# A hybrid trunk layer on eight cores: attention in steps of both maps, with convolution work between them

**Profile.** One profiled execution on the slowest core, in us unless ns is written; L12 is line 12 of the kernel. 1 busy time (PEld: TensorE's weight loads), 2 busy tenths in 40 slices (PEclk: granted clock), 3 DMA queues, 4 the chain that ended last, 5 costly groups with the idle time before them and its releaser, 6 DMA issues.

```text
span 1053.3 us, 16638 instructions; the slowest of 8 cores (1048.8 to 1053.3 us)
## 1 busy us (share of the span) xinstructions
PE 907.8 (86%) x5638; PEld 484.4 (46%) x5732; DVE 345.6 (33%) x645; ACT 460.3 (44%) x944; POOL 74.5 (7%) x96
## 2 busy tenths in 40 slices
PE   1258999999999998779988888488999999999995
PEld 0123655555544653345544444244436555554455
DVE  2013322122103446735534443715552222210306
ACT  3116411111125556653399999348662111112332
POOL 1100000000000034440000000000000000000000
PEclk8588999999999989979999999689999999999998
DMA  9990286974801194154420000091206660542103
GB/s 171 167 212 25 38 133 111 154 127 77 145 1 40 32 161 119 70 109 72 81 41 2 2 2 2 1 153 33 56 1 110 101 110 14 97 73 38 51 31 120
DMA packets 21825, 81.18 MB, mean 77 GB/s; under 512 B 4336, under 2 KB 7792, under 8 KB 14960
## 3 DMA queue, kind: packets, MB, share of 16 engines
q0 software_dynamic: 11136, 62.98, 36.1%
q1 hardware_dynamic: 10608, 17.13, 4.8%
HBM read 132.60 MB, written 10.49 MB: 136 GB/s over the span
## 4 chain that ended last, share of the span: by engine, by line
PE 66%; ACT 13%; issue 7%; DMA 7%; DVE 5%; ACTq 0%; another core or an unknown queue 0%; DVEq 0%; POOL 0%; SPq 0%; POOLq 0%
PE ps L463 19%; PE ps L418 15%; PE ps L426 15%; ACT R L897 7%; PE ps L584 5%; DMA xTs<-xT 4%; DMA ring<-up 3%; PE ps L530 2%; PE ps L632 2%; ACT R L700 2%; DVE SC L969 1%; PE ps L551 1%; PE ps L382 1%; PE ps L399 1%; PE ps L594 1%
## 5 line engine op out<-in xcount | busy, mean ns | idle before, releaser
L463 PE MATMUL ps<-R,ring 128*128 128x512 bf16 (+1 forms) x1233 | 237.6, 346 | 2.1 <-DVE acoef L926 1.3
L418 PE MATMUL ps<-R,ring 128*128 128x512 bf16 (+1 forms) x1026 | 215.2, 347 | 14.1 <-ACT R L700 6.6
L426 PE MATMUL ps<-R,ring 128*128 128x512 bf16 (+1 forms) x1046 | 213.2, 346 | 0.5
L709 ACT ACTIVATE SC<-ps 128x512 f32<-128x512 f32 (+1 forms) x132 | 69.3, 525 | 278.6 <-PE ps L418 270.3
L976 DVE TENSOR_TENSOR R<-ps,SC 128x512 bf16<-128x512 f32 (+1 forms) x132 | 79.5, 602 | 295.4 <-PE ps L426 258.9
L463 PEld LDWEIGHTS ps<-R,ring 128*128 128x128 bf16 x1248 | 122.8, 99 | 106.1 <-issue 3.3
L418 PEld LDWEIGHTS ps<-R,ring 128*128 128x128 bf16 x1056 | 103.3, 99 | 103.8 <-issue 21.7
L426 PEld LDWEIGHTS ps<-R,ring 128*128 128x128 bf16 x1056 | 103.9, 99 | 88.9 <-issue 3.8
L897 ACT ACTIVATE R<-ps,small 128x256 bf16<-128x256 f32 (+1 forms) x336 | 137.9, 629 | 1.2 <-DVE SC L1089 0.6
L632 PE MATMUL ps<-R 128*128 128x129 bf16 x800 | 80.2, 221 | 37.8 <-ACT R L897 25.7
L738 ACT ACTIVATE SC<-ps 128x512 bf16<-128x512 f32 (+1 forms) x72 | 37.8, 526 | 143.7 <-PE ps L463 119.4
(11 more groups left out here) (105 smaller groups left out, 540.6 us busy)
## 6 DMA issues: line engine op xcount, KB each, us to landing
ring<-up POOLq DMA_DIRECT2D x22, 1024.0 KB, 16.2
ring<-wmod POOLq DMA_DIRECT2D x18, 1024.0 KB, 12.7
ring<-dn POOLq DMA_DIRECT2D x8, 1408.0 KB, 13.2
yT<-xTs SPq DMA_DIRECT2D x16, 256.0 KB, 2.0
ring<-wc POOLq DMA_DIRECT2D x4, 768.0 KB, 18.3
vout<-R SPq DMA_DIRECT2D x10, 256.0 KB, 2.0
xTs<-xT SPq DMA_DIRECT2D x8, 256.0 KB, 6.7
xTs<-xT SPq DMA_DIRECT2D x2, 1024.0 KB, 26.4
```

What stands on the lines that cost most here:

```text
L418: mm = e.matmul(bank(q % 3, NB[b]), lhsT=w[:, k, 128 * mm_:128 * mm_ + 128], rhs=uB[b][:, k, :], start=(k == 0), stop=(k == 7))
L426: mm = e.matmul(bank(3 + q % 3, NB[b]), lhsT=w[:, k, 256 + 128 * mm_:256 + 128 * mm_ + 128], rhs=uB[b][:, k, :], start=(k == 0), stop=(k = ...
L463: mm = e.matmul(bank(g % 3, NB[b]), lhsT=w[:, k, col:col + 128], rhs=rhs[b][:, k, :], start=(k == 0), stop=(k == nk - 1))
L709: e.activation(out=sil[:, q % 2, 0:NB[b]], in_=bank(q % 3, NB[b]), func=AF.Silu).then_inc(AC.sem, AC("silu", s, q))
```

**Timings so far.**

| | us |
|---|---|
| median of 3 runs | 1057.24 (1055.8 to 1077.03) |
| the profiled execution | 1055.77, its span 1053.3 (core 4, the slowest) |
| spans of the cores | 1048.8 to 1053.3 |
| PE busy | 907.8 |
| ACT busy | 460.3 |
| DVE busy | 345.6 |
| convolution, first to last product | 469.4 to 523.6 |
| attention, first score to modulation products | 524.3 to 682.7 |
| first product of the output projection | 689.8 |

**Computes.**

```python
def block(qblk):
    s = jnp.einsum('bqhid,bkhid->bhiqk', qblk, k).astype(jnp.float32) * scale
    p = jax.nn.softmax(s, axis=-1)
    pd = (p[:, :, 0] - lam * p[:, :, 1]).astype(v.dtype)
    return jnp.einsum('bhqk,bkhe->bqhe', pd, v)
...
o = rmsnorm(o, subln_g) * (1.0 - lambda_init)
conv_out = bg * short_conv(cg * xc, conv_w)
out = jnp.concatenate([o.reshape(N, T, A), conv_out], axis=-1) @ w_o
```

**Change tried.** Attention is done in 104 steps instead of 208 iterations. A step takes both maps of one query block and one chunk of keys: two score products that follow each other, the first over rows 0 to 63, the second over rows 64 to 127 (instead of all 128 with zeros), into two neighbouring banks (0 and 1, or 2 and 3, in turn); one exponential of 1024 columns over both banks where one mask column serves (the cached chunks and the chunks of the other 512-token block, 8 of 12), two of 2 x 256 where it doesn't (4 of 12), one of 2 x 256 for the small block; and eight (four) products with the values into banks 4 to 6. Scores are issued one step ahead. The small block's units (two steps) come after the units of block 0 instead of at the end; block 1 comes last.

Only the convolution's groups 0 and 1 are done before attention. The 18 units of groups 2 and 3 are cut in parts (3, 3 and 2 of their 8 products, or 4 and 4 for 256 columns) and stand in 48 of the steps between scores and values, through bank 7; their copies all go to ACT (`conv_evac`), one at the end of each unit, and the rest to DVE, one piece a step. The modulation products stand in steps 84 to 87. The turns use bank 7 too. The accumulators of a unit are copied by three DVE instructions of up to 387 columns (two for a small unit), and the next unit's value products wait for them bank by bank; there is one set of banks instead of two. The last unit's turn comes after the sixth block of the output projection, and the ninth block waits for it. The working buffers move to other places in SBUF.

```diff
+NJ0 = 2
+PARTS = ([3, 3, 2], [4, 4])
...
-        PT = bf(R2, 12344, 13112).rearrange("p (i t) -> p i t", i=3)
+        PT = bf(R2, 12344, 13880).rearrange("p (i t) -> p i t", i=3)
...
+        zbs = [SC[:, 0:1280], SC[:, 3840:5120], SC[:, 0:1280], SC[:, 0:1280]]
+        y = SC[:, 1280:2560]
+        bgS = SC[:, 2560:3840]
+        OcA = SC[:, 3840:4872].rearrange("p (m t e) -> p m t e", m=2, t=4)
+        OcB = ring[:, 4096:5128].bitcast(F32).rearrange("p (m t e) -> p m t e", m=2, t=2)
+        o_t = SC[:, 4872:5384].rearrange("p (t e) -> p t e", t=4)
+        t1_t = SC[:, 5384:5896].rearrange("p (t e) -> p t e", t=4)
...
-        iters = []
-        for h in range(4):
-            for qb in range(2):
-                for m in range(2):
-                    for ci in range(12):
-                        if ci < 8:
-                            chunk = (128 * ci, ci, [ci * 4 + 2 * qb, ci * 4 + 2 * qb + 1])
-                        else:
-                            chunk = (1280 + 128 * (ci - 8), 10 + ci - 8, [32 + ci - 8])
-                        iters.append((h, m, 512 * qb, 512, 4, ci, 12, 2 * h + qb, chunk))
-        for h in range(4):
-            for m in range(2):
-                for ci in range(2):
-                    iters.append((h, m, 1024, 256, 2, ci, 2, 8 + h, (1024 + 128 * ci, 8 + ci, [36])))
-        NI = len(iters)
-        SBANKS = [0, 1, 7]
+        aunits = [(b, h) for h in range(4) for b in (0, 2)] + [(1, h) for h in range(4)]
+        steps, ends = [], {}
+        for un, (b, h) in enumerate(aunits):
+            for ci in range(12 if b < 2 else 2):
+                if b == 2:
+                    steps.append((un, b, h, ci, 2, 1024 + 128 * ci, 8 + ci, [36]))
+                elif ci >= 8:
+                    steps.append((un, b, h, ci, 12, 1280 + 128 * (ci - 8), 10 + ci - 8, [32 + ci - 8]))
+                elif ci // 4 == b:
+                    steps.append((un, b, h, ci, 12, 128 * ci, ci, [ci * 4 + 2 * b, ci * 4 + 2 * b + 1]))
+                else:
+                    steps.append((un, b, h, ci, 12, 128 * ci, ci, [ci * 4 + 2 * b]))
+            ends[un] = len(steps) - 1
+        NS = len(steps)
+        LAST = len(aunits) - 1
+        close_at, anorm_at, norm_at, turn_due = {}, {}, {}, {}
+        for un, (b, h) in enumerate(aunits):
+            n0 = ends[un] + (0 if un == LAST else 7 if b == 2 else 2)
+            close_at[n0] = un
+            anorm_at[n0 + 5] = un
+            norm_at[n0 + 6] = un
+            turn_due[un] = n0 + 8
+        cvparts = {512: PARTS[0], 256: PARTS[1]}
+        tasks, task_at, cv_end, turn_at = [], {}, {}, {}
+        n, wait_turns = 0, [un for un in range(LAST)]
+        todo = list(range(9 * NJ0, 36))
+        mods = [0, 1, 2, 3]
+        while todo or mods or wait_turns:
+            if wait_turns and turn_due[wait_turns[0]] <= n:
+                un = wait_turns.pop(0)
+                turn_at[n] = un
+                n += 2
+            elif todo:
+                u_, k0 = todo.pop(0), 0
+                for p in cvparts[NB[u_ % 3]]:
+                    task_at[n] = ("conv", u_, k0, k0 + p)
+                    k0 += p
+                    n += 1
+                cv_end[n - 1] = u_
+                n += 1
+            elif mods and not (wait_turns and turn_due[wait_turns[0]] <= n + 4):
+                for i in mods:
+                    task_at[n] = ("mod", i, 0, 0)
+                    n += 1
+                mods = []
+                n += 1
+            else:
+                n += 1
+        NT2 = max([NS] + [k + 1 for k in task_at] + [k + 1 for k in turn_at])
...
+                    if g == 8 and s == 1:
+                        e.wait_ge(DV.sem, DV["mixa", LAST])
...
+                    if s == 1 and g == 5:
+                        bank7_free()
+                        turn(LAST)
+                        bank7[:] = [DV, ("mixa", LAST)]
...
-                h, m, q0, nq, nt, ci, nch, un, (kc0, vt, bcols) = iters[n]
-                if n >= 3:
-                    e.wait_ge(AC.sem, AC["exp", n - 3])
-                e.matmul(bank(SBANKS[n % 3], nq), lhsT=KT[:, h, kc0:kc0 + 128], rhs=QT[m][:, h, q0:q0 + nq],
-                         start=True, stop=True).then_inc(MM.sem, MM("s", n))
+                un, b, h, ci, nch, kc0, vt, bcols = steps[n]
+                if n >= 2:
+                    e.wait_ge(AC.sem, AC["exp", n - 2])
+                for m in range(2):
+                    dst = bank(2 * (n % 2) + m, NB[b])
+                    lo, hi = BLK[b]
+                    r0 = 64 * m
+                    mm = e.matmul(dst, lhsT=KT[r0:r0 + 64, h, kc0:kc0 + 128], rhs=QT[m][r0:r0 + 64, h, lo:hi], start=True, stop=True,
+                                  skip_group_check=True)
+                mm.then_inc(MM.sem, MM("s", n))
+
+            def pv(n):
+                un, b, h, ci, nch, kc0, vt, bcols = steps[n]
+                nt = NB[b] // 128
+                e.wait_ge(AC.sem, AC["exp", n])
+                for i in range(2 * nt):
+                    m, t_ = i // nt, i % nt
+                    if ci == 0 and i % 3 == 0 and un > 0 and i // 3 < (3 if aunits[un - 1][0] < 2 else 2):
+                        e.wait_ge(DV.sem, DV["oc", un - 1, i // 3])
+                    mm = e.matmul(bank(4 + i // 3, 129, 129 * (i % 3)), lhsT=PT[:, n % 3, NB[b] * m + 128 * t_:NB[b] * m + 128 * t_ + 128],
+                                  rhs=Vaug[:, vt, h, 0:129], start=(ci == 0 and i % 3 == 0), stop=(ci == nch - 1),
+                                  skip_group_check=True)
+                mm.then_inc(MM.sem, MM("pv", n))
...
+                for n in range(NT2):
+                    if n + 1 < NS:
+                        emit_s(n + 1)
+                    if n in task_at:
+                        what, i, k0, k1 = task_at[n]
+                        if what == "conv":
+                            if k0 == 0:
+                                bank7_free()
+                            conv_part(i, k0, k1)
+                            if k1 == 8:
+                                bank7[:] = [AC, ("cv", i)]
+                        else:
+                            if i == 0:
+                                bank7_free()
+                            mod(2, i, i + 1)
+                            bank7[:] = [DV, ("modT", 2)]
+                    if n in turn_at:
+                        bank7_free()
+                        turn(turn_at[n])
+                        bank7[:] = [DV, ("mixa", turn_at[n])]
+                    if n < NS:
+                        pv(n)
+                e.wait_ge(AC.sem, AC["exp", NS - 1])
...
+            def conv_evac(u_):
+                j, typ, b = u_ // 9, u_ % 9 // 3, u_ % 3
+                lo, hi = BLK[b]
+                e.wait_ge(MM.sem, MM["cv", u_])
+                if typ == 0:
+                    e.wait_ge(DV.sem, DV["edge", j - 1])
+                else:
+                    e.wait_ge(DV.sem, DV["conv", j - 1, b])
+                e.activation(out=(zbs[j], y, bgS)[typ][:, lo:hi], in_=bank(7, hi - lo), func=AF.Copy).then_inc(AC.sem, AC("cv", u_))
...
+            def exp_step(n):
+                un, b, h, ci, nch, kc0, vt, bcols = steps[n]
+                e.wait_ge(MM.sem, MM["s", n])
+                if n >= 3:
+                    e.wait_ge(MM.sem, MM["pv", n - 3])
+                if b == 2:
+                    src = ps[:, 1024 * (n % 2):1024 * (n % 2) + 1024].rearrange("p (m t) -> p m t", m=2)[:, :, 0:256]
+                    ex = e.activation(out=PT[:, n % 3, 0:512].rearrange("p (m t) -> p m t", m=2), in_=src, func=AF.Exp,
+                                      bias=biasAll[:, 36:37], scale=0.125)
+                elif len(bcols) == 1:
+                    ex = e.activation(out=PT[:, n % 3, :], in_=ps[:, 1024 * (n % 2):1024 * (n % 2) + 1024], func=AF.Exp,
+                                      bias=biasAll[:, bcols[0]:bcols[0] + 1], scale=0.125)
+                else:
+                    for hf in range(2):
+                        src = ps[:, 1024 * (n % 2):1024 * (n % 2) + 1024].rearrange("p (m t) -> p m t", m=2)[:, :, 256 * hf:256 * hf + 256]
+                        dst = PT[:, n % 3, :].rearrange("p (m t) -> p m t", m=2)[:, :, 256 * hf:256 * hf + 256]
+                        ex = e.activation(out=dst, in_=src, func=AF.Exp, bias=biasAll[:, bcols[hf]:bcols[hf] + 1], scale=0.125)
+                ex.then_inc(AC.sem, AC("exp", n))
...
+                for n in range(NT2):
+                    if n < NS:
+                        exp_step(n)
+                    if n in cv_end:
+                        conv_evac(cv_end[n])
+                    if n in anorm_at:
+                        norm(anorm_at[n])
...
+            def o_copy(un, n):
+                b = aunits[un][0]
+                O = (OcA if b < 2 else OcB).rearrange("p m t e -> p (m t e)")
+                total = 129 * 2 * (NB[b] // 128)
+                e.wait_ge(MM.sem, MM["pv", n])
+                for i in range((total + 386) // 387):
```

(13 more changed lines are left out.)

227 lines of the change are left out of this document (105 added, 122 removed).

**After the run.** New time over old: 0.9744, so faster.

The ratio of the changed kernel to the kernel before is 0.9744 (95% interval 0.9716 to 0.9773): 27 us less. The profiled execution took 1029.9 us against 1055.8. The ratio leaves out executions in which one die ran slower at a lower clock, while the plain median, 1055.05 us, contains two of them. Forecast was 40.5 us less.

What follows compares the result with a forecast made beforehand. ACT bounds main attention, PE the convolution, waits the small units. Attention's 91 + 45.5 + 5 + 2 + 2 + 4 = 149.5 us, then 15.4 and 3.6, give 168.4; with convolution 195.5 against 236.0, 40.5 less: 1016 us, range 1006 to 1046.

Steps and rivals of the forecast that it cites:

- Rival 1: Score pairs in attention run one product after the other, 0.43 us instead of 0.22: 9 us more, 1025 us; chance 17%.
- rival 2: Each change of row shape on PE in the attention steps costs 0.17 us: 15 us more, 1031 us; chance 12%.
- The pair overlaps: In each attention step, two 64-row score products run beside each other on PE, together 0.22 us.
- Changes of shape: PE's switches between 64-row and 128-row products cost 0.04 us each, two in some 50 PE-bound steps: 4 us.
- Unit's ends: Last two steps of a convolution unit, exponential queued behind the copy: 2.98 us for 512 columns, 2.7 for 256.
- The 66 steps of the convolution: Attention steps of the interleaved convolution units: 12 units at 5.7 us and 6 at 3.8, 91 us.
- The other 38 steps: Four modulation steps 6 us, eight small 5, 26 bound by ACT at 1.10 each 29, roots 5.5: together 45.5 us.
- DVE: In attention, value products wait for accumulator copies at unit ends, 5 us, and taps delay copies by about 2 us.
- Output projection: Its first eight blocks behind attention take 15.4 us, plus 3.6 us waiting for squares queued behind the last unit's root.
- Rival 4: PE gets half its clock in the attention steps: 66 us more, 1081 us, slower than before; chance 9%.
- Rival 3: Score pairs run one after the other and each shape change costs 0.17 us: 28 us more, 1044 us; chance 13%.
- rival 5: The saving is larger, with wide exponentials at 0.95 us and DVE never late: 1008 us; chance 4%.

Runs made afterwards that it cites:

- apart: Changed kernel with the convolution or modulation part placed between a step's two 64-row scores; ratio 0.9929, 20 us slower than the change.
- full_rows: Changed kernel with both scores of a step over all 128 rows with zero rows, so no change of row shape; ratio 0.9751.
- evac_late: Changed kernel with only the convolution's copy on ACT moved one step back, behind the next exponential; ratio 0.9633.
- conv_score_first: conv_first with each score pair issued two steps ahead, ahead of the value products, as in score_first; ratio 0.9619.
- norm_late: Changed kernel with ACT's part of the last unit's norm placed after the output projection's third block instead of ahead of its first; ratio 0.9712.
- conv_first: Changed kernel with all four convolution groups ahead of attention, as before the change; ratio 0.9755.
- score_first: Changed kernel with each step's score pair issued ahead of the value products of the step two before it; ratio 0.9732.

**Why the prediction was right or wrong.**

The direction was right and the size was not: 27 us instead of 40.5. The measured time lies inside the range, but outside my forecast's own (1008 to 1022), between rivals 1 (1025) and 2 (1031).

- *Convolution moved, 27.1 us:* right within 1 us; 28.2 stay ahead.
- *The pair overlaps:* right. 0.39 us for two, and apart shows the second to be free. Rival 1 is out. The Trainium skill, "TensorE: Matmul & The Clock Gate", Part 3, says that products on different row groups overlap, and the trace agrees with it: 0.39 us for the pair, 0.39 for one score alone in apart.
- *Changes of shape:* the term that failed. I took 0.04 each and 4 us in all; it is 0.10. Steps with three products take 1.53 instead of 1.36 and 1.32 instead of 1.13 with two, in 48 steps 9 us, and the 18 steps behind them take some 0.3 each more than forecast, 5 us, of which the changes are 0.2 in each. full_rows shows the balance: pair and changes together cost what two full products do. The mechanism of rival 2 (0.17 each, 1031) was the right one at 0.6 of its price, and its sign, a gap of 0.1 without a semaphore, is what the trace shows. The 0.04 had no row behind it: the row shapes that alternated before all used 128 rows. The Trainium skill, "TensorEngine Tiling (Array Packing)", Key Properties, says that changing the tiling mode drains TensorE, and the 0.10 at each change in this trace agrees with it.
- *Unit's ends, 2.98 and 2.7 us:* the mechanism was right, the size short by the changes of shape: 3.37 and 3.16. What I didn't see is that it could be had for nothing, 12 us by evac_late. I costed the order as given. One of the two steps of an end is among the 48 above, so its part in the shortfall is counted there.
- *The 66 steps of the convolution:* 91 us forecast (and 4 for shapes, set apart), 111 in this trace: of the 20 over 91, 14 by the two points above, the rest by waits for DVE (up to 2.1 us at a time) and, on this core, a low clock behind the longest of them. On three cores whose clock stayed full it was 109.3.
- *The other 38 steps:* 45.5 us forecast and 2 for start and end; 50.4 measured with both. The plain ones alternate between 1.00 and 1.35, 1.17 where I had 1.10: I took ACT for the bound and gave no price to the loop from an exponential over eight value products and a pair to the exponential after the next, which is longer than ACT's 1.02. conv_score_first shows it.
- *DVE:* 7 us forecast for unit ends and taps; PE waited 6.5 for DVE there. The 3.3 us through bank 7 are on top of it; in the prediction bank 7 stands only as an instance under rival 1.
- *Exponentials of 1024 columns at 1.04:* right within 0.03: two take 2.12 us from start to end and one lasts 1.11, so they start 1.01 apart.
- *Output projection:* the wait of 3.6 us right; the half clock behind it, 3 us, not foreseen, though the earlier trace rows showed just that. Without both, in norm_late, the eight blocks take 15.5 us, the 15.4 of the sum.
- *Rival 4 (half clock in the steps):* not there: 0.99 on the slowest core, 0.95 on the lowest. But apart, with 0.91 on four cores, shows that it was nearer than I thought.
- *Rival 3 and rival 5:* not seen.

The time lies inside the range because the range was wide enough for the rivals. The sum itself missed by 13 us, with each of its three stretches on the slow side.

What stays open: what starts each low stretch, in conv_first and elsewhere. The longest in the changed kernel's attention are on two cores, 10 us at 0.50 from 631 on. They begin in the modulation products, and on one of the two PE had been busy for 15.7 of the 20 us before. Nor does any run show why PE stops in the midst of these products in score_first.

**What to carry to other kernels.**

Where one engine's work is put between another's, what counts is which instruction stands behind a wait: a copy out of PSUM belongs behind the next piece of the loop, not ahead of it (12 us here for moving one line), and scores belong ahead of the value products that wait for the last exponential (14 us from conv_first to conv_score_first). Products over half the rows overlap only as neighbours and cost something at each change of shape, so a single pair between full-row products is worth next to nothing here. Several pairs in a row would share the two changes; no run tries that. An edit that brings nothing in a kernel where its engine is tight can gain in one where that engine has slack (the copy on ACT: 3 us to the slower side, then 5 us to the faster), so try it again after the others.

**What the runs showed of the hardware.**

- Two products of 512 columns over rows 0 to 63 and 64 to 127 into two banks: 0.39 us from start to modelled end for both, one alone 0.38. The next product of the other shape starts 0.32 us after the first (0.22 for a stream of one shape), and the first score 0.55 after eight products of 129 columns start (0.45 without the change).
- PE's granted clock went between 1.2 and 2.4 GHz within attention. In conv_first it fell to 1.2 GHz (0.57 to 0.66 in the means of the stretches) after stretches in which PE was busy for 6.4 of 9.0 and 10.8 of 14 us. On the slowest core of the changed kernel it stayed at 2.4 GHz but for one stretch in attention and one behind it.
- The cores of one execution differ in this: over attention 0.95 to 1.00 in the changed kernel, 0.92 to 0.99 in conv_first, 0.91 to 0.96 in apart, and 1.00 on all eight in full_rows. So a comparison of two kernels' attention by their slowest cores mixes the edit with the clock.
